# MoE down projection with the tokens as the stationary side, and up bodies of 128, 160 and 192 columns

## The edit

The down projection is turned round: `actT` (128 tokens) is the stationary side and `w2` streams through in two halves of 512 columns, so that the result has tokens as rows. If the expert has more than 128 tokens, a further pass takes the other 64 tokens, with the two column halves written to the lower and the upper 64 partitions of one PSUM bank. Bias and move to `ysb` are one VectorE addition for each half; the bias of the expert is loaded as a row broadcast to all partitions. `yT`, the output transposes and ScalarE's bias copies and moves go away. The input transposes take whole 128-row blocks in two pairs, behind each half of the down projection. The up projection has bodies of 128, 160 and 192 columns.

```diff
-VARIANTS = (144, CAP)
+VARIANTS = (P, 160, CAP)
...
-        yT = c(KD * CAP, "p (k n) -> p k n", k=KD)
+        b2row = c(D)
...
+            def load_b2(e, s):
+                sp_.dma_start(b2row, b2[0, bass.ds(e, 1), :].to_broadcast([P, D])).then_inc(s, 16)
+
...
             load_down(0, moe["wD_in"])
+            load_b2(0, moe["b2_in"])
             with sp_.Fori(0, E - 1) as e:
                 sp_.wait_ge(moe["up"], e * 8 + 4)
                 load_up(wA, 0, e + 1, moe["wA_in"])
                 sp_.wait_ge(moe["up"], e * 8 + 8)
                 load_up(wB, HALF, e + 1, moe["wB_in"])
-                sp_.wait_ge(moe["down"], e * 8 + 8)
+                sp_.wait_ge(moe["down"], e * 2 + 2)
+                sp_.wait_ge(moe["extra"], e + 1)
                 load_down(e + 1, moe["wD_in"])
-
-            sp_.wait_ge(moe["down"], 8 * E)
+                sp_.wait_ge(moe["y_moved"], e * 4 + 4 + PRIMED)
+                load_b2(e + 1, moe["b2_in"])
...
                 gather(token_a[:, bass.ds(e + 2, 1)], token_b[:, bass.ds(e + 2, 1)], moe, e + 1)
-                store(choice_a[:, bass.ds(e, 1)], choice_b[:, bass.ds(e, 1)], moe, e)
+                store(choice_a[:, bass.ds(e + 1, 1)], choice_b[:, bass.ds(e + 1, 1)], moe, e)
                 pool.wait_ge(moe["stored"], e * 32 + 32)
                 pool.sem_inc(moe["rows_free"], 1)
-            store(choice_a[:, E:E + 1], choice_b[:, E:E + 1], moe, E)
             pool.wait_ge(moe["x_turned"], 4 * (E + 1))
...
@@ -942,30 +944,11 @@
                 b = bank(4 + q % 2)
                 for kk in range(2):
                     k = 2 * q + kk
-                    last = pe.transpose(b[:, kk * CAP:kk * CAP + P], xg[:, 0, k * P:(k + 1) * P], ident[:, :])
-                    if with_b:
-                        last = pe.transpose(b[:, kk * CAP + P:(kk + 1) * CAP], xg[0:CAP2, 1, k * P:(k + 1) * P],
-                                            ident[0:CAP2, 0:CAP2])
+                    for a in range(2 if with_b else 1):
+                        last = pe.transpose(b[:, (2 * kk + a) * P:(2 * kk + a + 1) * P], xg[:, a, k * P:(k + 1) * P], ident[:, :])
                 last.then_inc(ns["x_turned"], 1)
-            def y_turn(ns, n, q, copied, steps=4):
-
-
-                half, a = divmod(q, 2) if steps == 4 else (q, 0)
-                if a == 0:
-                    pe.wait_ge(ns["y_copied"], copied - 4 + 4 * half + PRIMED)
-                if q == 0:
-                    pe.wait_ge(ns["y_moved"], n * steps + PRIMED)
-                if q >= 2:
-                    pe.wait_ge(ns["y_moved"], n * steps + q - 1 + PRIMED)
-                    carried(pe)
-                rows = P if a == 0 else CAP2
-                for kk in range(4):
-                    k = 4 * half + kk
-                    last = pe.transpose(bank(6 + q % 2)[0:rows, kk * P:(kk + 1) * P], yT[:, k, a * P:a * P + rows], ident[:, :])
-                last.then_inc(ns["y_turned"], 1)
-
-            def up(ns, n, cols, between=None):
+            def up(ns, n, cols):
                 for m in range(KF):
                     buf = wA if m < 4 else wB
                     if m == 0:
@@ -976,36 +959,30 @@
                         pe.wait_ge(ns["gated"], n * 8 + m - 1)
                     for g in range(2):
                         for k in range(KD):
+                            if m == g == k % 2 == 0:
+                                pe.wait_ge(ns["x_copied"], n * 4 + k // 2 + 1 + PRIMED)
                             last = pe.matmul(bank(m % 2)[:, g * CAP:g * CAP + cols], buf[:, k, g, (m % 4) * P:(m % 4 + 1) * P],
                                              xT[:, k, 0:cols], start=(k == 0), stop=(k == KD - 1))
                     last.then_inc(ns["up"], 1)
-                    if between:
-                        between(m)
-
-            def down(ns, n, cols, between=None):
-                def part(m, k):
-                    return pe.matmul(bank(2 + m % 2)[:, 0:cols], wD[:, k, m * P:(m + 1) * P], actT[:, k, 0:cols],
+
+            def down(ns, n, h, moved):
+
+                pe.wait_ge(ns["y_moved"], moved)
+                for k in range(KF):
+                    if h == 0:
+                        pe.wait_ge(ns["act"], n * 8 + k + 1)
+                    last = pe.matmul(bank(2 + h), actT[:, k, 0:P], wD[:, k, h * HALF:(h + 1) * HALF],
                                      start=(k == 0), stop=(k == KF - 1))
-
-                pe.wait_ge(ns["wD_in"], n * 16 + 16)
-
-                for m in range(2):
-                    for k in range(KF - 1):
-                        if m == 0:
-                            pe.wait_ge(ns["act"], n * 8 + k + 1)
-                        part(m, k)
-                pe.wait_ge(ns["act"], n * 8 + KF)
-                for m in range(2):
-                    part(m, KF - 1).then_inc(ns["down"], 1)
-                if between:
-                    between(1)
-                for m in range(2, KD):
-                    pe.wait_ge(ns["y_copied"], n * 8 + m - 1 + PRIMED)
-                    for k in range(KF):
-                        last = part(m, k)
-                    last.then_inc(ns["down"], 1)
-                    if between:
-                        between(m)
+                last.then_inc(ns["down"], 1)
+
+            def down_rest(n):
+
+                pe.wait_ge(moe["y_moved"], n * 4 + PRIMED)
+                for k in range(KF):
+                    for h in range(2):
+                        last = pe.matmul(bank(6)[h * CAP2:(h + 1) * CAP2, :], actT[:, k, P:CAP], wD[:, k, h * HALF:(h + 1) * HALF],
+                                         start=(k == 0), stop=(k == KF - 1))
+                last.then_inc(moe["extra"], 1)
...
-            pe.wait_ge(final["cleared"], 2)
+            pe.wait_ge(final["cleared"], 1)
             for q in range(4):
                 x_turn(moe, 0, q)
             with nc.Fori(0, E, 1, engines=[pe.engine], hint_back_edge=True) as e:
                 n = pe.value_load(cnt[0:1, bass.ds(e, 1)], min_val=0, max_val=S)
-
-                y_turn(moe, e, 0, e * 8)
-                y_turn(moe, e, 1, e * 8)
-                pe.wait_ge(moe["x_copied"], e * 4 + 4 + PRIMED)
-
-                def last_rows(m):
-                    if 2 <= m <= 3:
-                        y_turn(moe, e, m, e * 8)
-
-                def next_rows(m):
-                    if 1 <= m <= 4:
-                        x_turn(moe, e + 1, m - 1)
-
-                by_count(n, lambda cols: (up(moe, e, cols, last_rows), down(moe, e, cols, next_rows)))
-            for q in range(4):
-                y_turn(moe, E, q, E * 8)
+                by_count(n, lambda cols: up(moe, e, cols))
+                pe.wait_ge(moe["wD_in"], e * 16 + 16)
+                for h in range(2):
+                    down(moe, e, h, e * 4 + h - 3 + PRIMED)
+                    for q in (2 * h, 2 * h + 1):
+                        x_turn(moe, e + 1, q)
+                with pe.If(n <= P):
+                    pe.sem_inc(moe["extra"], 1)
+                with pe.Else():
+                    down_rest(e)
+                pe.nop()
...
-            def sigmoids(ns, n, between=None):
+            def sigmoids(ns, n):
                 for m in range(KF):
                     act.wait_ge(ns["gated"], n * 8 + m + 1)
                     if m >= 2:
                         act.wait_ge(ns["act"], n * 8 + m - 1)
                     act.activation(ep[:, m % 2, 2, :], ep[:, m % 2, 0, :], ACT.Sigmoid, scale=ALPHA).then_inc(ns["sig"], 1)
-                    if between:
-                        between(m)
-
-            def y_move(ns, n, q, steps=4):
-
-                if q == 0 and ns is moe:
-                    act.wait_ge(ns["rows_free"], n + PRIMED)
-                half, a = divmod(q, 2) if steps == 4 else (q, 0)
-                rows = P if a == 0 else CAP2
-                act.wait_ge(ns["y_turned"], n * steps + q + 1)
-                act.activation(ysb[0:rows, a, half * HALF:(half + 1) * HALF], bank(6 + q % 2)[0:rows, :], ACT.Copy).then_inc(ns["y_moved"], 1)
-
-            def bias_copy(ns, n, e):
-                for m in range(KD):
-                    act.wait_ge(ns["down"], n * 8 + m + 1)
-                    act.activation(yT[:, m, :], bank(2 + m % 2)[:, 0:CAP], ACT.Identity,
-                                   bias=b2T[:, bass.ds(e * 8 + m, 1)]).then_inc(ns["y_copied"], 1)
-
-            for stage in (moe, over):
-                act.sem_inc(stage["y_copied"], PRIMED)
-                act.sem_inc(stage["y_moved"], PRIMED)
-            act.wait_ge(final["cleared"], 2)
+
+            act.wait_ge(final["cleared"], 1)
             with act.Fori(0, E) as e:
-                sigmoids(moe, e, lambda m: y_move(moe, e, m) if m <= 3 else None)
-                bias_copy(moe, e, e)
-            for q in range(4):
-                y_move(moe, E, q)
+                sigmoids(moe, e)
...
-            def x_copy(ns, n, cols=CAP):
-                for q in range(4):
+            def x_copy(ns, n, some=range(4), cols=CAP):
```

(96 more changed lines are left out.)

## The computation

```python
def moe_ffn(h, w_router, b_router, w1, b1, w2, b2):
    logits = (h @ w_router).astype(jnp.float32) + b_router.astype(jnp.float32)
    top_v, top_i = lax.top_k(logits, TOP_K)          # 4 of 32
    gates = jax.nn.softmax(top_v, axis=-1)
...
    def expert_block(args):
        xb, e = args
        gu = xb @ w1[e] + b1[e]
        gate = jnp.minimum(gu[:, :D_FF], SWIGLU_LIMIT)
        lin = jnp.clip(gu[:, D_FF:], -SWIGLU_LIMIT, SWIGLU_LIMIT)
        act = gate * jax.nn.sigmoid(SWIGLU_ALPHA * gate) * (lin + 1.0)
        return act @ w2[e] + b2[e]
...
    y = y_pad[dest] * sg[:, None].astype(y_pad.dtype)
    return jax.ops.segment_sum(y, st, num_segments=N)
```

## Baseline

| quantity | value |
| --- | --- |
| time, median of 3 runs | 2917.84 us (2917.02 to 2926.14) |
| profiled execution, its own time | 2921.21 us |
| span of its trace | 2919.5 us |
| PE busy | 2745.2 us (94%) |
| VectorE busy | 884.3 us (30%) |
| ScalarE busy | 691.5 us (24%) |
| mean DMA rate over the span | 172 GB/s |
| expert loop, first up matmul to last | 1022.6 to 2821.4 us |
| PE busy and DMA in the window 1500 to 1700 us | 199.60 us of 200; 0.69 of the engines' time, 250 GB/s |
| granted TensorE clock in that window | 1.00 |

### Profiler output for the unedited kernel

The page is one execution under the profiler, slowest core; times in us unless marked ns, Lnnn a source line. Parts: engine busy times, 40 slices in busy tenths (PEclk is TensorE's granted clock), DMA queues, the critical chain, the costliest instruction groups (busy, mean ns, idle before and its releaser), DMA issues.

```text
span 2919.5 us, 48382 instructions
## 1 busy us (share of the span) xinstructions
PE 2745.2 (94%) x18187; PEld 2418.1 (83%) x18188; DVE 884.3 (30%) x2122; ACT 691.5 (24%) x1429; POOL 263.5 (9%) x400
## 2 busy tenths in 40 slices
PE   6999999999999699999999999999999999999990
PEld 4776667777547599999999999999999999999990
DVE  3554454443214312212222222221122222222227
ACT  4443444443115111111111111111111111111112
POOL 2000000000001500000001001010000100000005
PEclk9999999999999699999999999999999999999995
DMA  5110111111010437757766776675657766666727
GB/s 175 41 39 19 39 47 43 42 42 52 1 58 37 149 135 259 272 198 254 253 236 230 256 270 250 248 254 202 218 201 254 254 242 224 222 240 248 264 108 302
DMA packets 245713, 501.93 MB, mean 172 GB/s; under 512 B 39264, under 2 KB 65712, under 8 KB 244640
## 3 DMA queue, kind: packets, MB, share of 16 engines
q1 hardware_dynamic: 229584, 467.34, 44.7%
q0 software_dynamic: 16080, 33.94, 3.6%
HBM read 485.06 MB, written 40.57 MB: 180 GB/s over the span
## 4 chain that ended last, share of the span: by engine, by line
PE 90%; DVE 5%; issue 3%; DMA 1%; ACT 1%; POOL 0%; SPq 0%; DVEq 0%; ACTq 0%; POOLq 0%
PE PS L979 37%; PE PS L987 18%; PE PS L673 8%; PE PS L679 4%; PE PS L810 4%; PE PS L965 2%; PE PS L947 2%; PE PS L771 2%; DVE xres L1655 2%; PE PS L719 2%; PE PS L945 2%; PE PS L760 1%; PE PS L688 1%; PE PS L686 1%; PE PS L825 1%
## 5 line engine op out<-in xcount | busy, mean ns | idle before, releaser
L979 PE MATMUL PS<-hT,arena 128*128 128x144 f32 (+1 forms) x8192 | 1102.9, 296 | 5.1 <-issue 5.1
L979 PEld LDWEIGHTS PS<-hT,arena 128*128 128x128 f32 x8192 | 1090.3, 190 | 5.5 <-issue 5.5
L987 PE MATMUL PS<-work,arena 128*128 128x144 f32 (+1 forms) x4096 | 588.7, 300 | 3.2
L987 PEld LDWEIGHTS PS<-work,arena 128*128 128x128 f32 x4096 | 550.0, 190 | 17.1 <-DVE work L1598 8.4
L1605 DVE TENSOR_SCALAR hT<-PS,b1T 128x192 f32<-128x192 f32 x256 | 106.9, 418 | 1046.5 <-PE PS L979 1046.5
L1234 ACT ACTIVATE hT<-hT 128x192 f32<-128x192 f32 x256 | 92.9, 363 | 1004.3 <-DVE hT L1607 1004.3
L1250 ACT ACTIVATE work<-PS,b2T 128x192 f32<-128x192 f32 x256 | 104.4, 420 | 548.7 <-PE PS L987 548.7
L673 PE MATMUL PS<-hT,arena 128*128 128x512 f32 x512 | 223.5, 597 | 11.0 <-ACT work L1147 5.8
L673 PEld LDWEIGHTS PS<-hT,arena 128*128 128x128 f32 x512 | 97.2, 191 | 132.1 <-issue 132.1
L1589 DVE TENSOR_TENSOR hT<-PS,vecT 128x384 f32<-128x384 f32 x132 | 73.5, 557 | 355.1 <-PE PS L947 355.1
L679 PEld LDWEIGHTS PS<-arena,hT 128*128 128x128 f32 x1024 | 115.6, 192 | 3.8 <-issue 3.8
(11 more groups left out here) (191 smaller groups left out, 2380.5 us busy)
## 6 DMA issues: line engine op xcount, KB each, us to landing
arena<-in_w SPq DMA_DIRECT2D x128, 2048.0 KB, 12.2
arena<-in_w SPq DMA_DIRECT2D x32, 4096.0 KB, 12.9
arena<-in_w_in SPq DMA_DIRECT2D x24, 512.0 KB, 5.2
arena<-y_rows SPq DMA_DIRECT2D x4, 2048.0 KB, 12.4
work<-y_rows SPq DMA_DIRECT2D x4, 2048.0 KB, 14.1
work<-na_bias SPq DMA_DIRECT2D x4, 1472.0 KB, 6.1
xres<-in_x SPq DMA_DIRECT2D x8, 512.0 KB, 12.2
h_rows<-work SPq DMA_DIRECT2D x8, 512.0 KB, 3.1
```

The source lines that it names most:

```text
L979: last = pe.matmul(bank(m % 2)[:, g * CAP:g * CAP + cols], buf[:, k, g, (m % 4) * P:(m % 4 + 1) * P], xT[:, k, 0:cols], start=(k == 0), st ...
L987: return pe.matmul(bank(2 + m % 2)[:, 0:cols], wD[:, k, m * P:(m + 1) * P], actT[:, k, 0:cols], start=(k == 0), stop=(k == KF - 1))
```

## Measured

The edit saved 6.1% of the run time.

The changed kernel takes 2743.0 us (median of 4 runs, 2740.07 to 2745.46) against 2918.8 us before, a ratio of 0.9392 with a 95% interval of 0.9378 to 0.9406: 175.8 us less. The span of the profiled execution went from 2919.5 to 2738.3 us, PE's busy time from 2745.2 to 2559.0.

The account below looks back on a forecast made before the run. The prediction took PE's instructions to bound the expert loop: savings of 56, 67, 45 and 22 us make 190, less 15 given back, from 2918.8 us to a forecast of 2745 us, range 2700 to 2840.

Parts of the forecast that it names:

- PE sets the pace of the loop and nothing hides it: Expert loop: PE is busy practically the whole time, nothing else comes near, so what its instructions lose the time loses.
- Output transposes: After the down projection: eight take 1.04 us and 16 per expert are removed, saving 67 us.
- Input transposes: Expert loop: eight plain ones take 1.04 us, alternating groups of four 0.87; 3.5 us becomes 2.1, saving 45 us.
- Down projection: From 588.7 us to 447 us for 512-column instructions plus 120 us for the rest pass, saving 22 us.
- The rest pass: Down projection beyond 128 tokens: runs for about 16 experts at about 7.5 us each, 120 us in all.
- The two halves of the rest pass side by side: Rest pass: column halves use different halves of the array; if side by side, about 7.5 us each time.
- Up bodies: Up projection: 16 experts at 128 columns, 8 from 144 to 160, 5 from 192 to 160, 3 stay; saves 56 us.
- 15 us given back for branches and for waits on VectorE: Expert loop: 15 us lost to one more branch per expert and first up matmuls waiting on VectorE, which moves output too.
- The weights still land in time: Weight loads: 12 MB in about 46 us for a small expert needs some 270 GB/s, against 250 before.
- The strongest way to the other side: Rest halves in sequence lose 112 us, stalls of some 3 us per expert 81 more: 2936 us; slower given 0.04.

## Review

### Why the prediction came out right, and where its terms were wrong

The main cause of the 175.8 us is that PE, which is busy almost without a break in the expert loop, got less to do: its busy time fell from 2745.2 to 2559.0 us. Runs that put back one part each say which parts. With the old up bodies of 144 and 192 columns put back into the changed kernel it took 2780.4 us, so the bodies of 128, 160 and 192 give 37.4 us, and the turned down projection with the transposes that changed with it 138.4. Of these 138.4 us, 64.6 are the input transposes in whole 128-row blocks (with every second one cut back to 64 rows the changed kernel took 2807.6 us), and 56.2 are the 16 output transposes per expert that the turned projection makes unnecessary (with 16 transposes added per expert it took 2799.2 us). That leaves about 18 us for the down projection itself.

The forecast of 2745 us is 2 us from the measured 2743.0, but that is partly luck: the terms missed in both directions.

- PE sets the pace of the loop and nothing hides it: right. Sixteen transposes added per expert cost 56.2 us, 1.75 us per expert both in the trace and in the time.
- Output transposes, forecast 67 us: they were worth 56. The step took 1.04 us for eight from one timeline row, which includes the end of the last one; in an unbroken chain eight take 0.87 us.
- Input transposes, forecast 45 us: right in the cause, too low in size. A group of four went from 0.77 us in the chain to 0.44; with four groups per expert, 3.1 us became 1.75, 43 us over 32 experts. The step left out the matmuls behind a group: 16 instructions of the down projection took 2.16 us there, and 16 in an unbroken stretch take 1.96, which is another 26 us over the loop. The sum, 69 us, fits the 64.6 us of the run. The reason is the shape. With small and large transposes alternating again the changed kernel took 2807.6 us, and with the same ones sorted by size 2768.4. The Trainium skill, TensorEngine Tiling (Array Packing), section Tiling Modes, states that a change of tiling mode drains the engine. The trace agrees for the change between 128 and 64 rows, at 0.08 to 0.15 us each, the upper end an estimate; the output transposes of the kernel before, half of them with 64 columns over all rows, show no such cost (eight in 0.87 us).
- Down projection, forecast 22 us: its busy time fell by 39.5 (588.7 to 549.2), but 26 us of that are the matmuls stretched by the small transposes, so some 14 are its own. The rest pass was mis-sized: 14 passes, 99.2 us busy, and not 16 of 7.5 us, 120 in all. The instructions of 512 columns came out near, 450.0 us against 447.
- The two halves of the rest pass side by side: right, and it decided the sum. Forced into the same partitions, the pass took 13.88 us in place of 7.02 and the kernel 2839.5 us. The Trainium skill, TensorEngine Tiling (Array Packing), section Theoretical Speedup, gives up to 2x for a side of at most 64; the trace has 1.98.
- Up bodies, forecast 56 us: 43 by the chain, and 37.4 by the run, in which the longer wait of the first pass is counted too. Most of the miss is the guess of how many experts fall in each class: 16 that go from 144 to 128 columns, 8 from 144 to 160 and 5 from 192 to 160, against 18, 6 and 2. With that guess and the prices of the chain it would have been 51. The rest is the price of 124 ns for an instruction at 144 columns, a busy time divided by a count, which was stretched by the transposes between the blocks; a 144-column pass without them takes 31.36 us, 122.5 ns each.
- 15 us given back for branches and for waits on VectorE: about half of it was there, in one place. In steady passes the chain holds PE alone. Only the first pass waits longer before its first up matmul, 13.38 us against 5.07. With the two old bodies in the changed kernel it was 5.64 us, so the wait goes with the number of bodies.
- The weights still land in time: right. PE waited for none from 1060 to 2650 us, at a mean of 273 GB/s.
- Not foreseen: the gain of the small bodies hangs on the rest of the change. Put into the kernel before alone they brought nothing (2917.0 us, ratio 1.0001), although PE's busy time fell by 51.7 us: PE's waits for which the profile shows no cause rose by 46 us, and the queue of instruction loads moved 109 packets in place of 30. Three bodies of 144, 160 and 192 in the kernel before made it 30 us slower, and a fourth up body in the changed kernel made it 22 us slower although both had less to compute. Counting PE's matmuls and weight loads as the trace does, the loops that ran without such waits hold about 1,650 (the kernel before, two bodies of 816 and 16 outside them) and 1,700 (changed kernel, with three bodies); those that waited hold about 2,200 and 2,460. So it is the size of the loop's code and not the number of bodies. The change fits because it took the down projection and all transposes out of the bodies.

The Trainium skill, Runtime: NRT & Kernel Launch, section Instruction fetch mechanics, states that PE holds 2048 instructions, refilled in blocks of 256, and that a taken branch whose target is outside the current two-page window stalls until it is fetched. The trace agrees with the first: the loops without waits are below that number, those with waits above it (it counts matmuls and loads alone), and a packet of the queue is 16.4 KB (1.79 MB/109). The same section of the Trainium skill calls the store a FIFO whose prefetch is purely sequential. The runs differ from that and from a window of two pages, as code once loaded was used again: the kernel before went round its loop of 1,650 from 1320 to 2840 us without one packet of that queue.

The strongest way to the other side, rest halves one after the other and 3 us of stalls per expert, did not occur: the first was worth 96.5 us when forced, the second was zero in steady passes.

What stays open: why the stalls stand at some passes and not at others, and what the wait of the first pass is made of. In the run with the small bodies alone the 8 us ones stand where a 160-column pass had come behind a 128-column one, and only there. No run put the whole input transposes into the kernel before alone.

### What to carry to other kernels

Where PE bounds a loop, look at which operand is stationary: holding the tokens and streaming a weight of 512 columns gives the result in rows and makes the output transposes unnecessary, though the projection's own PE time hardly changed here (some 14 us of 588.7). A remainder of 64 stationary columns costs half if its two halves go to different partitions. Do not alternate transposes of 128 and 64 rows: a whole one in place of a small one was the larger gain, and if both are needed, sort them. Specialised bodies pay only as long as the whole loop's code is held; take everything that does not depend on the size out of the branches, and look at the instruction queue's packets and at waits on issue (those for which the profile names no cause) before crediting a saving of busy time. Price an instruction by an unbroken stretch of the chain, not by busy time over count where others stand between, nor by a single row of a short group.

### What the runs showed of the hardware that was not expected

- A loop with some 2,200 to 2,460 PE matmuls and loads stalls for instructions: up to 8.5 us at a time, 22 to 42 us in all after the first pass. One of 1,700 does not stall after its first pass and moves no packet of the instruction queue from 1060 to 2650 us.
- Eight float32 transposes take 0.87 us if all are 128x128, 1.12 us sorted by size and 1.70 us alternating with 64x64 ones, and the matmuls behind the small ones lose 0.19 us more: making an operand smaller made the kernel 64.6 us slower.
- Two 64-column stationary halves on different PSUM partitions stream 512 columns each in 7.02 us for 32 instructions, against 13.88 us on the same partitions, in float32.
